# Gated DeltaNet inside a decoder layer: key and query norms folded into per-token scalars, T turned instead of multiplied at each level, first blocks made within the recurrence

## What was changed

k and q keep their lengths. The sums of their squares per token become scalars, which are applied where a per-token factor stands already: `weight` = beta / |k|^2 takes the place of beta, in U_ and in vn; Vt is multiplied with |k| (`root_nk`) on its way out of PSUM; the norm of q and its factor go into the epsilon of the norm of o (`nq`). The 9 spreading matmuls, twice a head, the products on DVE and one power on POOL are gone.

In a level, the product for the new T is gone. When DVE has updated Tt, PE transposes it into dn_p0 and dn_p1 (`turn_bank`) and ACT copies it to T. The level's order on PE is now: M for both halves, the new Tt for both, the transposes of both, and then one piece of other work: transposes of k (level 0), query products (levels 1, 2), transposes of v (level 3), of the last head's o (level 4).

Key products, decay, U_, the first Tt and its transpose are made in the recurrence of the head before, so Tt has two buffers and the recurrence's results lie in two banks. PE takes 104 items in 24 slots, three of them ahead of slot 0. ACT and DVE have a list of side work by slot (`beside`). The decode stage scales by the norms that it is handed in `norm_s`, with 8 more small operations on DVE and two blocks more in one matmul.

In the diff the first `beside` is ACT's, the second DVE's; the last piece is POOL's list.

```diff
-        big = [sb(f"big{i}", [P, NC, P]) for i in range(5)]
-        Tt, M, Vt, Kdec, o_all = big
-        sqs = m.ring[:, 5, 2 * P * NC:2 * P * NC + TOK]
+        Tts = [sb(f"Tt{i}", [P, NC, P]) for i in range(2)]
+        Vt, Kdec, o_all = (sb(n, [P, NC, P]) for n in ("Vt", "Kdec", "o_all"))
+        sqs = sb("sqs", [P, TOK])
+        M = sqs[:, 0:NC * P].rearrange("p (c k) -> p c k", c=NC)
...
+        side_bank = [x[4], bankp[2].rearrange("p (c k) -> p c k", c=4)]
+        turn_bank = [b.rearrange("p (c k) -> p c k", c=4) for b in bankp[0:2]]
+        ks_ps, v_ps, ds_ps = (x[4][:, i, :] for i in range(3))
+        qs_ps, o2_ps = (x[3][:, i, :] for i in range(2))
...
+        def items_upto(slot):
+            return -(-ITEMS * (slot + 1) // 24)
...
-                                for t, n, col in chunks_of(j):
-                                    mm = nc.tensor.matmul(bankp[j][:, col:col + n],
-                                                          bcast(rs[0:n, which, 1, t:t + 1], [n, P]), m.ident[0:n, 0:n],
-                                                          start=True, stop=True)
...
+                def project(h, part, j, weights):
...
+                    if j == 0 and i >= 2:
+                        pe.wait_ge(S["ssq_kept"], 2 * h + i - 1)
...
+                def head(h):
...
+                    for part in ("k", "q"):
+                        for j in range(G3):
+                            yield from project(h, part, j, weights)
+                    yield from key_products(h, 0)
+                    yield from square_sums(h, 0)
+                    yield from decay_sums(h)
+                    for j in range(2):
+                        yield from project(h, "v", j, weights)
+                    yield from key_products(h, 1)
+                    yield from project(h, "v", 2, weights)
+                    yield from square_sums(h, 1)
+                    for j in range(2):
+                        yield from project(h, "z", j, weights)
+                        yield from turn_first(h, j)
+                    yield from project(h, "z", 2, weights)
...
+                def levels(h):
...
+                    pe.wait_ge(S["evac_act"], 12 * (h + 1))
                     for lev in range(6):
                         for u in range(2):
...
-                            if lev < 5:
-                                for c in range(4):
-                                    mm = nc.tensor.matmul(x[u][:, c, :], Tt[:, 4 * u + c, :], M[:, 4 * u + c, :],
-                                                          start=True, stop=True)
-                                mm.then_inc(S["TM_done"], 1)
...
+                        for u in range(2):
+                            pe.wait_ge(S["Tt_updated"], 12 * h + 2 * lev + u + 1)
+                            for c in range(4):
+                                mm = nc.tensor.transpose(turn_bank[u][:, c, :], Tt[:, 4 * u + c, :], m.ident)
+                            mm.then_inc(S["turned_T"], 1)
+                        if lev == 0:
+                            turn_keys_values(h, 0)
+                            turn_keys_values(h, 1)
+                        elif lev < 3:
+                            query_products(h, lev - 1)
+                        elif lev == 3:
+                            turn_keys_values(h, 2)
+                            turn_keys_values(h, 3)
+                        elif h:
+                            turn_o(h - 1, 0)
+                            turn_o(h - 1, 1)
...
                             if h >= 0:
                                 recur(h, c, point)
-                            fill(source, 4)
-                    fill(source, 200)
+                            fill(source, items_upto(3 * c + point) - filled)
...
+                def beside(h, slot):
...
+                    elif slot == 10:
+                        silu(h, "k")
+                        square(h, "k")
+                        evacuate(h, "q", 0)
+                        evacuate(h, "q", 1)
+                    elif slot == 12:
+                        evacuate(h, "q", 2)
+                    elif slot in (13, 14):
+                        exponentiate(h, slot - 13)
+                    elif slot == 16:
+                        silu(h, "q")
+                        evacuate(h, "v", 0)
+                    elif slot == 17:
+                        square(h, "q")
+                        evacuate(h, "v", 1)
...
+                    elif slot == 23:
+                        first_T(h)
+                        evacuate(h, "z", 2)
...
+                def keep_sums(h, w):
                     dve.wait_ge(S["ssq_done"], 2 * h + w + 1)
+                    nc.vector.tensor_scalar(m.norm_s[:, w, h:h + 1], bankp[0][0:NB, NT:NT + 1], EPS, None, ALU.add)
+                    if w:
+                        nc.vector.tensor_scalar(nq[:, h % 2], bankp[0][:, 0:NT], EPS, EPS * DK, ALU.add, ALU.mult
+                                                ).then_inc(S["ssq_kept"], 1)
+                        return
...
+                    nc.vector.tensor_tensor(weight[:, h % 2], beta[:, :, h], inv_nk, ALU.mult
+                                            ).then_inc(S["weight_ready"], 1)
...
+                def beside(h, slot):
+                    taps = {7: ("k", 1), 8: ("k", 2), 9: ("k", 3), 13: ("q", 1), 14: ("q", 2), 15: ("q", 3),
+                            20: ("v", 1), 21: ("v", 2), 22: ("v", 3)}
+                    if slot == 12:
+                        keep_sums(h, 0)
+                    elif slot == 19:
+                        keep_sums(h, 1)
+                    elif slot in taps:
+                        conv_taps(h, *taps[slot])
+                    if slot in (14, 17):
+                        lower(h, slot // 17)
+                    elif slot in (15, 18):
+                        first_Tt(h, slot // 18)
...
+                        root(g)
+                        masked(g, 0, 0)
+                        masked(g, 0, 1)
                         tap0(g, "v")
...
+                        masked(g, 1, 0)
+                        masked(g, 1, 1)
+                    if h >= 0:
+                        rstd_o(h)
```

More of the change, by code:

```diff
@@ new lines, in project @@
+                def project(h, part, j, weights):
+                    i = W_ORDER.index(part)
+                    if i == 0 and j == 2 and h >= 2:
+                        pe.wait_ge(S["oT_ready"], 2 * (h - 1))
+                    elif i == 0 and j == 2 and h == 1:
+                        pe.wait_ge(S["kv_ready"], 4)
+                    if j == 0 and i >= 2:
+                        pe.wait_ge(S["ssq_kept"], 2 * h + i - 1)
+                    elif i:
+                        pe.wait_ge(S["evac_act"], 12 * h + 3 * (i - 1) + j + 1)
+                    for k in range(KD):
+                        mm = nc.tensor.matmul(bankp[j][:, 0:C3], weights[:, k, WPOS[part], :],
+                                              m.hT[:, k, j * C3:(j + 1) * C3], start=(k == 0), stop=(k == KD - 1))
+                        if k == KD - 1:
+                            mm.then_inc(S["projected"], 1)
+                        yield
@@ new lines, in square_sums @@
+                def square_sums(h, w):
+                    pe.wait_ge(S["evac_act"], 12 * h + (7 if w else 4))
+                    pe.wait_ge(S["squared"], 2 * h + w + 1)
+                    for t in range(NT + 1):
+                        n = P if t < NT else NB
+                        mm = nc.tensor.matmul(bankp[0][0:n, t:t + 1], sqs[:, t * P:t * P + n], m.ones[:, 0:1],
+                                              start=True, stop=True)
+                    mm.then_inc(S["ssq_done"], 1)
+                    yield
@@ new lines, in recur @@
+                            if h:
+                                pe.wait_ge(S["oT_ready"], 2 * h)
+                            pe.wait_ge(S["aT_ready"], 2 * (h + 1))
+                        nc.tensor.matmul(ks_ps, k, state, start=True, stop=True).then_inc(S["ks_done"], 1)
+                        if n:
+                            pe.wait_ge(S["o_added"], n)
+                        if c == 0:
+                            pe.wait_ge(S["Tt_updated"], 12 * (h + 1))
+                        nc.tensor.matmul(qs_ps, q, state, start=True, stop=True).then_inc(S["qs_done"], 1)
```

544 lines of the change are left out of this document (251 added, 293 removed).

## What the kernel has to compute

```python
qd = _l2norm(qd) * (DN_DK ** -0.5)            # qd, kd, vd: silu(causal conv of h @ W_in)
kd = _l2norm(kd)                              # x * rsqrt(sum(x*x) + EPS)
decay = exp(where(causal, gc_i - gc_j, -inf)) # gc: running sum of g within a chunk
lower = where(strict, (kd*beta) @ kd.T * decay, 0.0)
tmat = inverse(lower + eye)
u = tmat @ (vd * beta);  w = tmat @ (kd * beta * exp(gc))
a_intra = q @ k.T * decay
v_new = u - w @ S
o = (q * exp(gc)) @ S + a_intra @ v_new
S = S * exp(gc_last) + (k * exp(gc_last - gc)).T @ v_new
o_d = _rmsnorm(o, dn_norm_g) * silu(z)
```

## The kernel as it stood

| what | us |
|---|---|
| median of three runs | 3282.34 |
| lowest and highest of them | 3281.74, 3296.43 |
| the profiled execution | 3294.77 |
| its span, first to last instruction | 3293.0 |
| start of the recurrence of head 0 | 1048.8 |
| start of the recurrence of head 7 | 1918.9 |

### Its profile

One profiled execution on the slowest core, in us unless ns is written; L12 is line 12 of the kernel. 1 busy time (PEld: TensorE's weight loads), 2 busy tenths in 40 slices (PEclk: granted clock), 3 DMA queues, 4 the chain that ended last, 5 costly groups with the idle time before them and its releaser, 6 DMA issues. The chain is left out here.

```text
span 3293.0 us, 34661 instructions
## 1 busy us (share of the span) xinstructions
PE 2941.5 (89%) x13592; PEld 2036.2 (62%) x13592; DVE 972.4 (30%) x1877; ACT 579.4 (18%) x1310; POOL 536.8 (16%) x542
## 2 busy tenths in 40 slices
PE   7999999996599999999999987999999499999991
PEld 4555776774177778778778776888865244444440
DVE  3232222222623434434434433222112411111113
ACT  2111111111012222222222223111100011111110
POOL 3122212211412222222222211000000000000002
PEclk9999999998679999999999968999999699999996
DMA  6002002002401101101100024564021299999984
GB/s 210 11 11 90 16 21 68 26 30 95 166 0 26 27 1 27 27 1 27 27 1 27 27 78 160 175 216 139 22 98 58 80 414 397 375 380 383 389 342 164
DMA packets 161558, 397.88 MB, mean 121 GB/s; under 512 B 10651, under 2 KB 102043, under 8 KB 149087
## 3 DMA queue, kind: packets, MB, share of 16 engines
q1 hardware_dynamic: 151662, 361.58, 30.0%
q0 software_dynamic: 6176, 21.83, 1.9%
q10 hardware_dynamic: 3584, 12.58, 1.0%
HBM read 323.01 MB, written 73.14 MB: 120 GB/s over the span
## 5 line engine op out<-in xcount | busy, mean ns | idle before, releaser
L440 PE MATMUL at_p<-ring,hT 128*128 128x512 f32 x1152 | 532.5, 610 | 1.6 <-PEq L2571 1.6
L998 PE MATMUL dn_p<-hT,ring 128*128 128x344 f32 x1536 | 481.0, 459 | 5.0 <-DVE dn_rs L1322 5.0
L440 PEld LDWEIGHTS at_p<-ring,hT 128*128 128x128 f32 x1152 | 304.2, 273 | 161.6 <-issue 81.3
L998 PEld LDWEIGHTS dn_p<-hT,ring 128*128 128x128 f32 x1536 | 282.0, 193 | 127.4 <-DVE dn_rs L1322 6.6
L1765 PE MATMUL mx_prod<-hT,ring 128*128 128x256 f32 (+1 forms) x1024 | 233.2, 381 | 2.9 <-PEq L2571 2.9
L1765 PEld LDWEIGHTS mx_prod<-hT,ring 128*128 128x128 f32 x1024 | 194.4, 190 | 31.1 <-issue 3.1
L2477 DVE TENSOR_TENSOR ex_hid<-ex_ps_u,ex_gated 128x512 f32<-128x512 f32 (+1 forms) x32 | 22.2, 692 | 508.8 <-PE ex_ps_u L2412 274.1
L1506 POOL TENSOR_TENSOR ring<-ring,dn_level 128x512 f32<-128x512 f32 x96 | 123.8, 1308 | 185.6 <-PE dn_x L1081 135.6
L566 DVE COPY oBT<-at_p 128x256 f32<-128x256 f32 (+1 forms) x96 | 52.5, 547 | 299.7 <-PE at_p L490 299.6
L1457 POOL TENSOR_SCALAR ring<-ring,conv_w 128x1024 f32<-128x1024 f32 x24 | 68.4, 2848 | 427.3 <-ACT ring L1177 427.3
L1765 PE MATMUL mx_prod<-oBT,ring 128*128 128x256 f32 (+1 forms) x512 | 119.7, 388 | 12.2 <-DMA ring<-in_w_out_b 12.2
(11 more groups left out here) (411 smaller groups left out, 4024.2 us busy)
## 6 DMA issues: line engine op xcount, KB each, us to landing
ring<-in_w_e_gate SPq DMA_DIRECT2D x32, 2048.0 KB, 11.5
ring<-in_w_e_up SPq DMA_DIRECT2D x32, 2048.0 KB, 14.9
ring<-in_w_e_down SPq DMA_DIRECT2D x32, 2048.0 KB, 13.4
y_scratch<-tails SPq DMA_DIRECT2D x16, 2048.0 KB, 8.5
ring<-in_w_in SPq DMA_DIRECT2D x13, 2048.0 KB, 14.2
ring<-in_w_in SPq DMA_DIRECT2D x32, 512.0 KB, 6.7
ring<-in_cache_swa_kv SPq DMA_DIRECT2D x6, 2048.0 KB, 13.8
mx_w_a<-in_w_out_a SPq DMA_DIRECT2D x32, 256.0 KB, 3.1
```

Source lines behind the costliest of these rows:

```text
L440: mm = nc.tensor.matmul(bank, perm_tokens(m.hT, g, t, k), weights[:, k, :], start=(k == 0), stop=(k == KD - 1))
L998: mm = nc.tensor.matmul(bankp[j][:, 0:C3], weights[:, k, WPOS[part], :], m.hT[:, k, j * C3:(j + 1) * C3], start=(k == 0), stop=(k == KD - 1))
```

## Timing with the edit

The edit saved 3.2% of the run time.

| what | before | after |
|---|---|---|
| median, us | 3282.04 (4 runs) | 3182.47 (4 runs) |
| lowest and highest | 3281.45, 3296.43 | 3173.9, 3185.03 |
| ratio, 95% interval | | 0.9679, 0.9658 to 0.9699 |
| the profiled execution, its span | 3294.77, 3293.0 | 3173.9, 3172.2 |

What follows compares the result with a forecast made beforehand. PE's own list was taken as the bound. A pass of 73.4 + 33.3 + 0.3 + 3.6 + 3.5 = 114.1 us saves 71 in seven; head 0 saves 13, decode loses 1: 3282.3 - 83 = 3199, range 3170 to 3245.

Steps and rivals of the forecast that it cites:

- 4.4 us of PE gone: Spreading of the norm factors: removing its matmuls takes 4.4 us a pass off PE.
- The forecast's level: Levels with T turned: each takes 5.95 us including 0.9 of other work, against 5.42 and none.
- the rest for clock and small waits: Whole pass: 3.5 us, one clock fall of 2.5 and 1.0 of small waits; bounds nothing and 6.0.
- (a): Recurrence, slot 12: the projection of v waits 0.6 us for DVE to copy the bank of the squares.
- (b): Recurrence, slot 18: the projection of z waits 2.3 us for DVE's copy of the bank; bounds 2.0 and 3.2.
- (c): First level: PE waits 0.7 us for the copy of the last third of z.
- Head 7 and decode: Head 7's recurrence and the decode stage: added small POOL and DVE operations lose 1 us.
- More waits in the recurrence: Rival, 0.20: DVE's dense list from slot 12 to 19 makes waits 9 us, not 3.6; 3242 us.
- Levels bound by hand-offs: Rival, 0.06: late updates, masks or ACT copies leave side work covering nothing, 7.5 us a pass more; 3259 us.
- The clock stays down in the levels: Rival, 0.08: the levels, with idle time and more transposes, run at 1.2 GHz; 3388 us, slower.
- The gain is given back: Rival, 0.04: work taken off PE returns as waits to the last microsecond; near 3282 us.
- costs nearly nothing where it stands: Side work in a level, 0.89 us: nearly free because it covers ACT's copies; a level without it ends at 5.4 to 6.

Runs made afterwards that it cites:

- fold_alone: The changed kernel with T made by a product again and the first blocks back between recurrence and levels; 3273.77 us, ratio 0.9966 to the kernel before.
- blocks_after: The changed kernel with key products, gate sums, decay, U_, first Tt and its transpose back between recurrence and levels; 3247.95 us, ratio 0.9900 to the kernel before.
- T_multiplied: The changed kernel with the new T made by a product with Tt again instead of a transpose; 3201.55 us, ratio 0.9746 to the kernel before.
- all_three: The changed kernel with q's sums copied earlier, side work between the transposes, and the wait for z behind level 0's M; 3143.47 us, ratio 0.9575 to before.
- side_between: The changed kernel with a level's side work put between the transposes of the two halves; 3175.39 us, ratio 0.9655 to the kernel before.
- keys_twice_sums: The changed kernel with q's sums copied ahead of Tt's second half and each key product made twice; 3190.35 us, ratio 0.9711 to the kernel before.

## Looking back

### Why the prediction was right, and where its terms were not

It was right in what bounds the stage: PE's list is the time, and work taken off it shortens the pass. It was short by 23 us of 106 in the DeltaNet part, and the terms of the three parts were further off than their sum. That the sum came as close as it did is in part luck.

**The split of the gain.** The busy time of PE over the seven passes, from the first clearing of the state to the last, is the most useful reading of the study. The columns are start:end, us, then PE's busy us (instructions) first, and the clock behind the engines. In order: before, fold_alone, blocks_after, T_multiplied, after, all_three.

```profile
1048.80:1918.90 870.10, 823.47 (x4886) 672.50 (x4886) 368.65 (x701) 208.64 (x406) 210.21 (x161) 0.97 0.07 18
```

```profile
1046.80:1907.50 860.70, 813.67 (x4632) 658.39 (x4630) 355.51 (x673) 206.68 (x406) 207.44 (x161) 0.93 0.07 18
```

```profile
1044.00:1880.60 836.60, 780.74 (x4352) 620.71 (x4350) 309.15 (x602) 248.52 (x476) 207.58 (x161) 0.94 0.07 19
```

```profile
1035.30:1833.00 797.70, 778.69 (x4632) 631.97 (x4630) 346.66 (x674) 204.34 (x406) 204.10 (x161) 0.98 0.08 20
```

```profile
1034.50:1813.50 779.00, 750.97 (x4352) 595.75 (x4350) 300.14 (x604) 246.35 (x476) 204.29 (x161) 0.99 0.08 20
```

```profile
1033.50:1781.30 747.80, 741.77 (x4352) 595.56 (x4350) 304.80 (x602) 246.35 (x476) 199.87 (x161) 1.00 0.08 21
```

Length less busy time is PE's idle time. Busy time at an equal count of instructions differs by the clock, and by the part of short waits that counts as busy: in the kernels that turn T, 0.57 - 0.24 = 0.33 us a level, some 11.5 in 35 levels.

- *Folding.* Predicted 4.4 us a pass, 31 in seven. Length fell by 9.4. The instructions are gone (4886 to 4632), the idle time is the same (46.6 and 47.0), but busy time fell by 9.8 only: 21 of 31 us came back through the clock, 0.97 to 0.93. Behind both sums, of k and of q, the next projection now runs at half clock for a stretch; 24 us are lost there in fold_alone and 1.7 in before, where the six instructions behind the sums take 2.00 us by the last row, which is the full clock. A smaller part of what came back belongs to the longer chain to the first Tt in fold_alone, not to the folding. The step that failed is "4.4 us of PE gone": the work was, the time was not.
- *Turning.* With blocks in the recurrence, 797.7 to 779.0: 18.7 us, 2.7 a pass. Without, 24.1. 280 instructions are gone in seven passes, 31 us by 0.11 each, and the falls cost 8.1 less. Against this stand the waits for Tt, 35 x 0.57 = 20, of which 9.0 show as idle time (19.0 to 28.0) and the rest is counted in busy time, so that this fell by 27.7. The forecast's level (5.42 + 0.89 for the side work to 5.95, 0.36 saved) gave 1.8 less 0.3 for the mask, 1.5 a pass. The level was right to 0.02; T_multiplied's level 0 takes 6.37, that of after 6.01 (1334.19 to 1340.20), the same difference of 0.36. Of the 2.7 a pass the other 1.2 lie beyond the levels: T_multiplied loses 14.8 us in its falls behind the sums of q and after 6.7, which is 8.1 / 7 = 1.2.
- *First blocks in the recurrence.* What is left of the forecast 10.2, about 4.3 a pass: waits of 5.2 gone (3.6, 0.9 and 0.7 with the squares), new ones of 3.6, and 2.5 off the rest for clock and small waits. Measured 860.7 to 797.7 and 836.6 to 779.0: 9.0 and 8.2 a pass, at an equal count of instructions. Idle time fell by 28.0 and 27.8, 4.0 a pass where the forecast's waits give 1.6, and busy time by 35.0 and 29.8, 4.6 a pass, where it had 2.5. Both terms were mis-sized, and they made the forecast time too high. Part of the excess lies in the experiment: both kernels without the blocks wait 5.6 to 5.9 us in the chain, where the kernel before waits 4.4 (fold_alone above), and how much of the 8.6 that is was not measured.

So the folding came out 3.1 a pass below its forecast, the turning 1.2 and the blocks 3.9 or 4.7 above theirs. They cancel in part: forecast 10.2 a pass, measured 13.0. All of the first two and about half of the third is the half-clock stretches.

**The terms of the new pass.** Recurrence 73.4 and levels 33.6 with the mask: the trace has 33.3 for the levels (1334.19 to 1367.50), so both lists stand. Wait (a) 0.34, not 0.6; (b) 1.67, not 2.3, outside its bounds of 2.0 to 3.2: the two passes on DVE took 0.71 and 0.68, so nothing was to be added for contention, and the copy was done 2.3 us after the slot's start and not 2.5; (c) 0.59, not 0.7. Together 2.6, not 3.6. The rest is 111.3 - 73.4 - 33.6 - 2.6 = 1.7, not 3.5, a fall of 1.7 in four passes of seven (1.0 a pass, where one of 2.5 was kept) and small waits. Both were too high, which makes the missing 2.8.

**Head 0**: 14.5 saved, 13 forecast. **Head 7 and decode**: 1 us lost was forecast. From the last clearing of the state to the stage behind decode it was 94.6 us and is 94.0, nothing lost. The clock fell there too, but later, so the 0.69 of the window above stands against 0.50 in the earlier trace rows.

**The rivals.** *More waits in the recurrence*: beside (a) to (c) and the 0.2 to 0.3 of the transposes, the list of PE's waits in the seven passes has only the one of 0.9 for a cleared state. *Levels bound by hand-offs*: 5.97 excludes it. *The clock stays down in the levels*: the window over levels 1 to 3 has 1.00 with PE busy for 18.99 of 19.80 us. The Trainium skill (TensorE: Matmul & The Clock Gate, Part 4, PE-mode transpose) has it that the full clock does not engage for transposes; where transposes and products mix as here, this trace disagrees. The granted clock of that window is 1.00, four transposes of Tt take 1345.27 - 1344.78 = 0.49 us in it, and four of k or o 0.44 (1358.48 - 1358.04 in side_between), as they do in the earlier trace rows. The clock does fall in this kernel, but elsewhere, behind the one-column sums; in the kernels with the chain between recurrence and levels it also falls behind the wait there, and is back up within level 0. *The gain is given back*: not for the whole, but for about two thirds of the folding it happened, through the clock and not, as I had it, through waits.

**The side work.** The forecast held that it "costs nearly nothing where it stands". It costs 0.77 to 0.85 us a level (5.97 against 5.2 and 5.12), nearly its own length of 0.89. It was no error of the sum, which had the level with it, but it hid where 0.4 us a level could be had: side_between's levels of 5.51 to 5.89 come near PE's bare list of 4 x 0.89 + 2 x 0.44 + 0.89 = 5.3.

**Open.** What decides in which passes the clock falls behind the sums. I had wait (b) as the cause, and keys_twice_sums showed that the fall comes without it. Equal rows with and without the fall leave only what lies further back, and no run here isolates that. A kernel with the sums taken off PE's one-column form was not tried, and none that is the kernel before with the folding alone.

### What to carry to other kernels

Where PE is the bound, price work taken off it in two sums: its instructions at the full clock, and the half-clock stretches that the new order has behind narrow matmuls and waits of some microseconds. Here the second took back about 21 of the folding's 31 us and added up to 35 to the gain of the first blocks. Tell the two apart with one window over an equal count of passes: length less busy time is idle, busy time at an equal count of instructions is mostly the clock, and a look at the starts of neighbouring rows says how much of it is short waits. And undo parts in pairs: turning alone on the old kernel gave 4 us and in the new one 22.

### What the runs showed of the hardware

- A fall of the clock behind 18 matmuls one column wide (1.97 us, PE busy throughout) costs 1.7 us in most places and 1.4 to 2.9 in all (4.4 to 5.9 us for ten instructions that take 3.0 without it), and it comes in 7, 4, 2 or 1 of 7 equal passes, in kernels that differ by a few microseconds elsewhere in the pass: passes of 106.8, 109.2 and 111.3 us had 2, 1 and 4 falls, passes of 110.6, 112.4 and 114.0 had 7.
- So one microsecond of added PE work cost 1.8 to 1.9 in the DeltaNet part (26.2 and 27.1 us for 8 x 1.79 = 14.3), and 1.6 to 2.2 by the ratios (22.7 and 31.8).
- The stages behind the DeltaNet part, the same in all kernels, took 1262.6 to 1279.5 us in the profiles, with a DMA share of 0.63 in before and 0.64 in after, and a clock of 0.94 and 0.95. I don't know why they vary.
